# Expert matrices kept in their natural row order in HBM, with the partition layout made by the load's access pattern

**Trace summary.** The page is one execution under the profiler, slowest core; times in us unless marked ns, Lnnn a source line. Parts: engine busy times, 40 slices in busy tenths (PEclk is TensorE's granted clock), DMA queues, the critical chain, the costliest instruction groups (busy, mean ns, idle before and its releaser), DMA issues.

```text
span 2378.9 us, 35517 instructions
## 1 busy us (share of the span) xinstructions
PE 1987.9 (84%) x16088; PEld 1638.4 (69%) x16092; DVE 892.9 (38%) x1246; ACT 655.5 (28%) x925; POOL 39.0 (2%) x42
## 2 busy tenths in 40 slices
PE   7877776777678777777668999999999999999999
PEld 7853333333477333343327998988998999998999
DVE  4621111111384111111115545655545454755554
ACT  4310000000262000000014444534444444534443
POOL 0000000000000000000000000300000000300000
PEclk9888888988797988988979999999999999999999
DMA  9358999999734799999983554544554555444551
GB/s 364 134 241 328 430 429 430 429 426 427 283 142 177 318 418 431 430 424 430 430 319 118 184 178 142 146 164 155 178 184 136 195 179 176 137 117 161 194 180 69
DMA packets 206914, 620.39 MB, mean 261 GB/s; under 512 B 10656, under 2 KB 165792, under 8 KB 182176
## 3 DMA queue, kind: packets, MB, share of 16 engines
q1 hardware_dynamic: 206752, 617.95, 67.6%
HBM read 616.88 MB, written 1.05 MB: 260 GB/s over the span
## 4 chain that ended last, share of the span: by engine, by line
PE 67%; DMA 19%; DVE 9%; ACT 2%; issue 1%; SPq 1%; ACTq 0%; DVEq 0%
DMA expert_ring_b<-in_moe_w_down 18%; PE ps L392 15%; PE ps L393 14%; PE ps L394 14%; PE ps L558 11%; PE ps L546 3%; PE ps L780 2%; PE ps L535 2%; DVE w_lo L1147 2%; PE ps L569 2%; PE ps L401 1%; DVE rinv L1158 1%; ACT w_hi L832 1%; DVE hT L1164 1%; PE ps L509 1%
## 5 line engine op out<-in xcount | busy, mean ns | idle before, releaser
L392 PE MATMUL ps<-h_hi,w_hi 128*128 128x256 f32 x2240 | 647.5, 289 | 37.8 <-DVE h_lo L1168 17.0
L393 PE MATMUL ps<-h_lo,w_hi 128*128 128x256 f32 x2240 | 640.2, 286 | 0.0
L394 PE MATMUL ps<-h_hi,w_lo 128*128 128x256 f32 x2240 | 639.8, 286 | 0.0
L1147 DVE TENSOR_TENSOR w_lo<-dense_ring,w_hi 128x1024 fp32r<-128x1024 f32 x384 | 467.9, 1231 | 450.9 <-ACT w_hi L832 450.3
L832 ACT CAST w_hi<-dense_ring 128x1024 fp32r<-128x1024 f32 x384 | 397.9, 1049 | 432.7 <-PE ps L394 423.7
L392 PEld LDWEIGHTS ps<-h_hi,w_hi 128*128 128x128 f32 x2240 | 435.3, 194 | 45.4 <-issue 26.8
L393 PEld LDWEIGHTS ps<-h_lo,w_hi 128*128 128x128 f32 x2240 | 436.7, 195 | 0.3
L394 PEld LDWEIGHTS ps<-h_hi,w_lo 128*128 128x128 f32 x2240 | 436.5, 195 | 0.0
L546 PE MATMUL ps<-expert_ring_a,work 128*32 128x256 f32 x2880 | 251.9, 416 | 114.0 <-DMA expert_ring_b<-in_moe_w_up 79.1
L558 PE MATMUL ps<-expert_ring_b,work 128*32 128x512 f32 x1024 | 262.4, 671 | 56.4 <-DMA expert_ring_b<-in_moe_w_down 50.8
L546 PEld LDWEIGHTS ps<-expert_ring_a,work 128*32 128x32 f32 x2880 | 152.2, 119 | 209.3 <-issue 153.3
(11 more groups left out here) (229 smaller groups left out, 1586.7 us busy)
## 6 DMA issues: line engine op xcount, KB each, us to landing
expert_ring_b<-in_moe_w_down SPq DMA_DIRECT2D x64, 2048.0 KB, 17.1
expert_ring_a<-in_moe_w_gate SPq DMA_DIRECT2D x60, 2048.0 KB, 14.2
dense_ring<-in_w_ffn_gu SPq DMA_DIRECT2D x88, 1024.0 KB, 4.9
expert_ring_b<-in_moe_w_up SPq DMA_DIRECT2D x32, 2048.0 KB, 21.4
expert_ring_a<-in_moe_w_up SPq DMA_DIRECT2D x30, 2048.0 KB, 17.6
dense_ring<-in_w_ffn_down SPq DMA_DIRECT2D x44, 1024.0 KB, 4.9
dense_ring<-in_w_in SPq DMA_DIRECT2D x26, 1024.0 KB, 5.0
dense_ring<-in_ab_w_in SPq DMA_DIRECT2D x10, 1024.0 KB, 11.1
```

Source lines behind the costliest of these rows:

```text
L392: mm(o, w[0], x[0], start=start, stop=False, **kw)
L393: mm(o, w[0], x[1], start=False, stop=False, **kw)
L394: return mm(o, w[1], x[0], start=False, stop=stop, **kw)
L1147: V.tensor_tensor(half_of(key, f, 1), tile_of(slot(key), key, f), half_of(key, f, 0).bitcast(F32), ALU.subtract).then_inc(remainder.up(key ...
```

**Timings so far.**

- three runs, median: 2375.7 us (2373.01 to 2380.67)
- the profiled execution's own time: 2380.67 us
- its span, first to last instruction: 2378.9 us
- mean granted clock of TensorE: 0.926
- PE busy: 1987.9 us (84%)
- DVE, ACT busy: 892.9 us (38%), 655.5 us (28%)
- read from HBM: 616.88 MB

**Computes.**

```python
for layer in range(2):                       # first block
    x = x + mixer(rms_norm(x))               # layer 0: mixer_ab, layer 1: a recurrent mixer (lru)
    h = rms_norm(x)
    x = x + hierarchical_moe(h)              # 32 experts a layer, 2 of them per token
x = rms_norm(x)
# of hierarchical_moe, for the tokens xb of expert e:
hid = silu(xb @ w_gate[e]) * (xb @ w_up[e])  # w_gate, w_up: (2, 32, 1024, 512)
y = (hid @ w_down[e]) * gate                 # w_down:       (2, 32, 512, 1024)
for l in range(2):                           # second block
    x = x + 0.5 * swiglu(...); x = x + mix(...); x = x + 0.5 * swiglu(...)
```

**Patch.** The host leaves the expert matrices in their natural row order: `moe_w_gate` and `moe_w_up` are (64, 1024, 512), `moe_w_down` is (64, 512, 1024). The load's source pattern picks row k*128+p for partition p, and the destination is written as (128, k, n). Each partition's 16 KB come from 8 runs of 2 KB that lie 256 KB apart (gate, up), or from 4 runs of 4 KB that lie 512 KB apart (down). The places in SBUF, the number of DMAs, their order, their waits and all compute instructions stay.

```diff
         def matrix_source(l, pr, s):
             e, m = 2 * pr + s % 2 + l * N_EXP, s // 2
-            return a[("moe_w_gate", "moe_w_up", "moe_w_down")[m]][e]
+            w = a[("moe_w_gate", "moe_w_up", "moe_w_down")[m]]
+            return w[e].rearrange("(k p) n -> p k n", p=P)
 
         def matrix(l, pr, s):
             dst, event = matrix_event(l, pr, s)
-            sync.dma_start(dst, matrix_source(l, pr, s)).then_inc(event.up(l, pr, s), 16)
+            k = KD if s < 4 else FE
+            sync.dma_start(k_view(dst, EXP_F // k), matrix_source(l, pr, s)).then_inc(event.up(l, pr, s), 16)
...
             def source(e, m):
                 w = a[("moe_w_gate", "moe_w_up", "moe_w_down")[m]]
-                return w[bass.ds(e + l * N_EXP, 1), :, :].rearrange("o p f -> p (o f)")
+                return w[bass.ds(e + l * N_EXP, 1), :, :].rearrange("o (k p) n -> p (o k) n", p=P)
...
-                                sync.dma_start(expert_ring[s], source(g * QUAD + 2 * pr + s % 2, s // 2)).then_inc(fm[s], 16)
+                                sync.dma_start(k_view(expert_ring[s], D_EXP if s < 4 else D),
+                                               source(g * QUAD + 2 * pr + s % 2, s // 2)).then_inc(fm[s], 16)
...
         elif n.startswith(("moe_w_gate", "moe_w_up", "moe_w_down")):
-
-            v = v.reshape(2 * N_EXP, -1, P, v.shape[-1]).swapaxes(1, 2).reshape(2 * N_EXP, P, EXP_F)
+            v = v.reshape(2 * N_EXP, *v.shape[2:])
         arrays[n] = v
```

**Estimate beforehand.** It took expert-matrix DMA to bound two stretches per layer: +36.2 us for packets, -3.2 for restarts, -1 for a wait for code, +32 on 2375.7, so 2408 us; own range 2400 to 2416, wider 2396 to 2428.

**Effect.** The kernel now needs 1.6% more time.

The changed kernel took 2416.52 us (median of 4 runs, 2414.16 to 2418.95) against 2377.37 us before (4 runs, 2373.01 to 2380.67). The ratio is 1.0161, with a 95% interval of 1.0148 to 1.0174: slower by 38 us. On record are 13 executions of the changed kernel in all, 2413.5 to 2419.0 us, with a median of 2415.0. The profiled execution took 2416.4 us, its span is 2414.6 us, so between the two profiled executions there are 35.7 us. The forecast was 2408, the range 2396 to 2428.

The account below looks back on a forecast made before the run.

Parts of the forecast that it names:

- A: Stretch in each layer: six expert matrices, issued from 159.7 us in layer 0, that PE waits for; +1.3 us a layer.
- C: Full-queue stretch in each layer, 217.7 to 604.5 us in layer 0, 78 matrices of pairs 3 to 15; +16.8 us.
- The price of a packet: In full DMA queues, 4.7 ns a packet plus 0.0368 ns a byte: gate or up +0.267 us, down +0.113.
- what comes back: At four starts from an empty queue, smaller packets land sooner, 0.8 us each: 3.2 us off.
- The code wait: At the end of layer 0's mixture, PE perhaps waits for code behind large packets: 1 us off, bounds 0 and 4.7.
- The HBM pattern: Rival: runs 256 or 512 KB apart slow gate and up loads to the 1 KB rate; +66 us, 2442; chance 0.12.
- The dry queue: Rival: the queue empties behind a blocked SP, one restart per pair; 60 us on top, 2468; chance 0.03.
- No change: Rival: packet size does not matter in this range of expert loads; 2372.5 us, within 0.3%; chance 0.04.
- faster: Rival: restarts (3.2 us) and PE's wait for code (4.7 us) come back, packets cost nothing; 2367.8 us; chance 0.03.

Follow-up runs that it names:

- e10: Kernel before with nine places for expert matrices instead of six and the last pair's up and downs loaded early: 2355.94 us, ratio 0.9913.
- e1: Kernel before's layout, 256 bytes put behind every run, giving the changed kernel's packets with neighbouring runs: 2413.56 us, ratio 1.0152 to before.
- e5: Changed kernel with all expert matrices in 8 KB packets, each partition's two runs 1 MB apart: 2380.67 us, ratio 1.0013 to before.
- e4: Changed kernel with gate and up in 1 KB packets, down still in 4 KB: 2446.11 us, ratio 1.0287 to before.
- e6: Changed kernel with natural rows in 16 KB pieces per partition, PE reading tokens and hidden columns in strides: 2417.01 us, ratio 1.0164 to before.

**Why the prediction held, and where it did not.**

*The bound and its place.* A and C grew as the transfers did: in the profiles A by 1.7 us in each layer (33.1 to 34.8 and 33.4 to 35.1 us from the first issue to the last landing), C by 16.4 and 17.0. Together 36.8 us, against 35.7 between the spans. The rest is small: A began 1.4 us sooner (158.3 instead of 159.7, and 158.3 in e10 too, which has 16 KB packets), the way from the end of A to C changed by -1.1 and +1.2 us, the one from C to the next A by -0.3, and all that follows the second C by +0.5.

*The price of a packet.* Interpolated as 80.2 and 155.6 ns, measured as 79.7 and 156.0, and confirmed over five layouts and both orders of loading. The sum of +36.2 us for A and C stands against 36.8. The Trainium skill (DMA: Bandwidth & Descriptors, Why small descriptors are slow (HBM only)) gives a fixed overhead of some 3 cycles per packet on trn2, and beside it 32 bytes of descriptor metadata for each DMA operation. An estimate from that page, 3 cycles of 850 MHz, is 3.5 ns and would make a gate dearer by 56 x 3.5 = 0.20 us; with one cycle more for the 32 bytes, if they move as the data do, it is 4.7 ns and 0.26 us. The trace has 4.7 ns and 0.267, so it agrees with the two together; no run here tells them apart.

*The step that failed: what comes back.* I took 4 x 0.8 = 3.2 us off (the rows themselves give 0.9 for 2 KB), since a load with small packets lands sooner from an empty queue by the earlier trace rows. Those rows are of 1 MB loads that stand alone; two 2 MB gates in a row do not behave so. At the four starts the first gate landed after 8.5, 8.1, 7.9 and 8.1 us before and after 8.0, 8.0, 8.2 and 8.5 with the change, where 7.4 was forecast: on average it did not move. The second gate landed 13.4 us after the first issue before (218.1 + 13.0 - 217.7) and 14.6 us after the change (217.3 + 14.2 - 216.9). By the prediction it should have been 0.3 us sooner, and it was 1.2 us later; at the first A it was 1.0 us later. Nothing of the 3.2 us came back: A and C together grew by 36.8 us, 0.6 more than the packets' price. e1, with the same packets, has 218.0 + 13.7 - 217.4 = 14.3 us, so most of it is not the pattern in HBM. What slows the second matrix after a start is open.

*The code wait.* The -1 us rested on the guess that the 6.71 us "issue" at the end of layer 0's mixture came from 16 KB packets. With 2 KB packets it is 6.44 us, so the guess is wrong, and at the end of layer 1 the piece grew from 1.97 to 3.11 us. Together they cost 0.9 us where 1 us was taken off. A full queue does not explain them either. In e10 the second piece is 6.32 us, and in its second half the DMA engines move nothing; in the kernel before they moved 369 GB/s all through its 1.97 us. Windows of e10 (two) and of the kernel before:

```profile
1212.60:1215.60 3.00, 0.00 (x0) 0.00 (x0) 0.00 (x0) 0.00 (x0) 0.00 (x0) 0.50 0.87 290
1215.60:1218.40 2.80, 0.00 (x0) 0.00 (x0) 0.00 (x0) 0.00 (x0) 0.00 (x0) 0.50 0.00 0
1240.10:1242.10 2.00, 0.01 (x1) 0.01 (x1) 0.00 (x0) 0.01 (x1) 0.00 (x0) 0.50 1.05 369
```

What PE waits for there stays open.

*The sum.* The forecast's difference was +32 us, the one of the medians is 39.2, the one of the two profiled executions 35.7. So the terms that did not come back are the 4 us between 32 and 35.7. The other 3.5 us lie within the 5 to 8 us over which single runs of a kernel spread; with all 13 executions of the changed kernel the difference is 37.6. The forecast also started from 2375.7 us, and the kernel before has a median of 2377.4 with its fourth run. The measured 2416.5 lies 0.5 us above the forecast's own range, 2400 to 2416, and inside the wider one.

*The rivals.* The HBM pattern had 0.12 and is refuted by the result itself (2442 was its time), by e1 and by e5. The dry queue had 0.03; SP did stand in its issues, and C still ran at its full rate, with e4 as the harder test. No change and faster fell with the measured 1.0161.

*A cover that I named too lightly.* The prediction said that PE waits for bytes and not the other way round. That is true, but by very little: the landings of its chain were 58.1 us apart against 58.4 us of transfers in a quad, and e6 shows that 4 us more of PE in a quad lengthen C. Plain addition worked because the change lengthened the side of the transfers alone. Here no PE work was added, so it did not matter.

**What to carry to other kernels.**

Where the transfers bound a stage, price a new access pattern by its number of packets: take two stretches of the same trace that are full of packets of different sizes, put a line through their times, and multiply by the matrices that land in the full stretches only. A wait of 20 us is not 20 us of cover if it starts with an issue that waits for the engine's own last use; ask for the length of the whole loop before work is hidden there. And where a natural order costs packets, look first whether the contraction can take rows p*k to p*k+k-1 in one partition, paid for once on a small operand.

**What the runs showed of the hardware.**

- A load's cost in a full queue was 4.7 ns a packet plus 0.0368 ns a byte per engine, a line through 1 KB (42.4 ns) and 16 KB (608.2 ns) that 2, 4 and 8 KB packets met, whatever the distance between the runs of a partition (0.25 KB beyond the run to 1 MB).
- SP's issue blocks as packets pile up: the issues of two gates of 64 packets per engine took 11.95 us together behind other matrices and 1.00 us on an empty queue, and 0.80 us with 8 packets per engine. C ran at a share of 1.04 all the same.
- A weight read with a stride of 8 floats is not free for PE: 32 matmuls of the gather took 7.9 instead of 3.8 us. Its weight loads had a median of 336 instead of 192 ns, its matmuls 403 instead of 275 ns.
- An ACT copy of 512 columns out of PSUM whose neighbouring elements go 128 floats apart took 1066 ns at the median instead of 594.
